# Three token mixers of a two-layer hybrid decoder on one core: another order of products, buffers and operand splits

**Profiler page.** The page is one execution under the profiler, slowest core; times in us unless marked ns, Lnnn a source line. Parts: engine busy times, 40 slices in busy tenths (PEclk is TensorE's granted clock), DMA queues, the critical chain, the costliest instruction groups (busy, mean ns, idle before and its releaser), DMA issues.

```text
span 2168.6 us, 29598 instructions
## 1 busy us (share of the span) xinstructions
PE 2017.5 (93%) x10924; PEld 1738.3 (80%) x10924; DVE 1624.8 (75%) x1873; ACT 1249.7 (58%) x1479; POOL 122.6 (6%) x124
## 2 busy tenths in 40 slices
PE   7899888989998899889979999999999999999996
PEld 7778787779998788777767878788887888878785
DVE  6657644655557657544649999899999999999996
ACT  4425324444445425324428778787777777787784
POOL 0110330000000200320000000000000000000000
PEclk9889999989999989899979999999999999999999
DMA  7324104535444233005428989899998989999893
GB/s 263 113 89 145 40 1 167 182 121 190 175 156 144 98 116 118 1 1 196 154 107 309 377 316 377 315 372 351 346 375 306 376 330 374 349 337 378 318 376 122
DMA packets 212833, 486.89 MB, mean 225 GB/s; under 512 B 10528, under 2 KB 14752, under 8 KB 212544
## 3 DMA queue, kind: packets, MB, share of 16 engines
q1 hardware_dynamic: 207936, 481.37, 61.1%
q10 hardware_dynamic: 4736, 3.40, 0.6%
HBM read 483.69 MB, written 1.05 MB: 224 GB/s over the span
## 4 chain that ended last, share of the span: by engine, by line
PE 77%; DVE 13%; issue 5%; ACT 3%; DMA 1%; POOL 1%; DVEq 0%; SPq 0%; POOLq 0%; ACTq 0%
PE bank L1192 8%; PE bank L1194 8%; PE bank L1193 8%; PE bank L1185 4%; PE bank L1187 4%; PE bank L1186 4%; DVE split L2258 2%; PE bank L905 2%; PE bank L589 2%; PE bank L590 2%; PE bank L591 2%; PE bank L1076 2%; PE bank L927 2%; PE bank L1078 2%; PE bank L1079 2%
## 5 line engine op out<-in xcount | busy, mean ns | idle before, releaser
L2258 DVE TENSOR_TENSOR split<-slab,split 128x1024 fp32r<-128x1024 f32 x672 | 799.2, 1220 | 47.9 <-ACT split L1655 28.0
L1655 ACT CAST split<-slab 128x1024 fp32r<-128x1024 f32 x672 | 697.2, 1050 | 153.3 <-PE bank L1194 93.9
L1192 PE MATMUL bank<-split 128*128 128x512 f32 x896 | 357.1, 399 | 12.4 <-DVE split L2258 12.2
L1194 PE MATMUL bank<-split 128*128 128x512 f32 x896 | 351.1, 392 | 0.0
L1193 PE MATMUL bank<-split 128*128 128x512 f32 x896 | 349.8, 390 | 0.0
L1983 DVE TENSOR_TENSOR split<-slab,split 128x1024 fp32r<-128x1024 f32 x138 | 168.1, 1224 | 145.1 <-ACT split L1534 144.4
L1534 ACT CAST split<-slab 128x1024 fp32r<-128x1024 f32 x138 | 143.9, 1049 | 191.2 <-PE bank L1036 63.2
L1192 PEld LDWEIGHTS bank<-split 128*128 128x128 f32 x896 | 168.8, 188 | 50.6 <-DVE split L2258 16.8
L1194 PEld LDWEIGHTS bank<-split 128*128 128x128 f32 x896 | 168.6, 188 | 36.5
L1193 PEld LDWEIGHTS bank<-split 128*128 128x128 f32 x896 | 169.1, 189 | 33.1
L1371 ACT CAST slab_r<-slab 128x1024 fp32r<-128x1024 f32 x100 | 103.7, 1048 | 154.2 <-PE bank L591 107.1
(11 more groups left out here) (356 smaller groups left out, 3517.8 us busy)
## 6 DMA issues: line engine op xcount, KB each, us to landing
slab<-in_moe_wg SPq DMA_DIRECT2D x112, 1024.0 KB, 7.4
slab<-in_moe_wu SPq DMA_DIRECT2D x112, 1024.0 KB, 7.5
slab<-in_moe_wd SPq DMA_DIRECT2D x112, 1024.0 KB, 7.2
slab<-in_w_in SPq DMA_DIRECT2D x32, 2048.0 KB, 7.9
slab<-in_w_branch SPq DMA_DIRECT2D x6, 2048.0 KB, 8.4
slab<-in_ffn_wg SPq DMA_DIRECT2D x5, 2048.0 KB, 7.6
slab<-in_ffn_wu SPq DMA_DIRECT2D x5, 2048.0 KB, 7.7
slab<-in_ffn_wd SPq DMA_DIRECT2D x5, 2048.0 KB, 7.8
```

The costliest lines, as they stand in the source:

```text
L1192: mm(out[:, :], e_xh[:, par, kt, :], hi[:, ws], start=kt == 0, stop=False)
L1194: m = mm(out[:, :], e_xh[:, par, kt, :], lo[:, ws], start=False, stop=kt == KT - 1)
L1655: up(copy(ring(i)[0], e_raw[h % RAW][:, (i % 2) * QUARTER:(i % 2 + 1) * QUARTER]), "m_hi")
L2258: up(TTo(lo, e_raw[h % RAW][:, (i % 2) * QUARTER:(i % 2 + 1) * QUARTER], plain(hi), ALU.subtract), "m_lo")
```

**Old kernel.**

| what | value |
|---|---|
| median of 3 runs | 2170.08 us (2169.63 to 2173.22) |
| the profiled execution: its own time, its span | 2170.51 us, 2168.6 us |
| PE busy | 2017.5 us, 93% |
| DVE busy | 1624.8 us, 75% |
| ACT busy | 1249.7 us, 58% |
| POOL busy | 122.6 us, 6% |
| mean granted clock of TensorE | 0.961 |

**Task.**

```python
for layer in range(2):
    h = rms_norm(x, norm1_w[layer])
    p_rw, p_ssm, p_ret, gate_logits = split(h @ w_in[layer])
    y_rw, v_first = rwkv7_mix(p_rw, ...)     # 8 heads of 64
    y_ssm = mamba2_mix(p_ssm, ...)           # 8 heads, state 128
    y_ret = retention_mix(p_ret, positions)  # rotates q and k first
    merged = sum(sigmoid(gate_logits[i]) * (y_i @ w_branch[layer, i])
                 for i, y_i in enumerate((y_rw, y_ssm, y_ret)))
    x = x + merged @ w_out[layer]
    h2 = rms_norm(x, norm2_w[layer])
    x = x + (swiglu(h2) if layer == 0 else moe_swiglu(h2))  # top 2 of 8
return rms_norm(x, final_norm_w)

def rwkv7_mix(p, ...):
    xm = p + (token_shift(p) - p) * mu       # r, k, v, xw, xa, xg
    ...
    kk = heads(k * k_k)
    kk = kk * rsqrt(maximum(sum(kk * kk, -1), 1e-24))
    k = k * (1 + (a - 1) * k_a)
    # layer 1: v = v + (v_first - v) * sigmoid(v0 + (v @ v_down) @ v_up)
    # state = state*w + (state @ -kk) (kk*a)^T + v k^T ;  y = state @ r
    # out = (group_norm(y) + bonus(r, k, r_k) * v) * g
```

**Change tried.** Retention's buffers move from the start of the shared area to parts that the SSM no longer uses; rotation and the turns (transposes) of the SSM's output come after the projection of retention's values. The low-rank columns, and RWKV's k and r columns, are projected among retention's products, and RWKV's v columns come last. The RWKV norm of kk is computed as exp(-0.5 ln) on ACT, where a square root on ACT and a reciprocal on DVE stood. Two elementwise products of the bonus term and a subtraction of the value residual move to POOL. The second half of gate 0 is cut into pieces that are put between steps of the RWKV core. Both halves of gate 1 use the operands of the mixer stage, straight behind the core. In the input norm each token tile's square and scaling come together. The last branch product finishes bank by bank.

```diff
--- before.py
+++ after.py
...
-MERGE_SEQ = [("gate", 1, 0), ("gate", 1, 1), ("branch", 0), ("gate", 2, 0), ("branch", 1), ("gate", 2, 1),
+MERGE_SEQ = [("branch", 0), ("gate", 2, 0), ("branch", 1), ("gate", 2, 1),
              ("branch", 2), ("out", 0), ("out", 1)]
 NM = 4 * len(MERGE_SEQ)
 MIX_SEQ = [("xbc", 0), ("xbc", 1), ("z",), ("rqk", 0), ("rqk", 1), ("rv",), ("rg",), ("lora",), ("rwk",), ("rwr",),
-           ("rwv",), ("gate", 0, 0), ("gate", 0, 1)]
+           ("rwv",), ("gate", 0, 0), ("gate", 0, 1), ("gate", 1, 0), ("gate", 1, 1)]
...
-        r_raw = area(0, 2048).rearrange("p (c t) -> p c t", c=8)
...
-        r_kv = area(36, 512).rearrange("p (c n) -> p c n", c=CT)
-        r_y = area(38, 1024).rearrange("p (t n) -> p t n", t=TT)
-        r_sq = area(42, 512)
+        r_raw = area(16.25, 2048).rearrange("p (c t) -> p c t", c=8)
...
         w_raw = area(0, 14 * 257).rearrange("p (c t) -> p c t", c=14)
+        w_rawv = area(62, 4 * 257).rearrange("p (c t) -> p c t", c=4)
+        w_d = area(66.25, 512).rearrange("p (c t) -> p c t", c=2)
...
@@ -720,7 +728,6 @@
                            start=True, stop=True)
                 full(m, ("yo", l))
                 query_keys(l, 3)
...
             def retention(l):
+                tiles(l, ("rv", l), [("rv", l, tt) for tt in range(TT)], "rv", 0)
                 for j in range(4):
                     need(pe, "qraw", l, j + 1)
                     b = open_bank(pe, "A", ("rot", l, j), "rot_used", l, j + 1)
                     full(mm(b[:, :], cst("swap"), r_raw[:, 2 * j:2 * j + 2, :], start=True, stop=True), ("rot", l, j))
-                tiles(l, ("rv", l), [("rv", l, tt) for tt in range(TT)], "rv", 0)
+                turn_y(l, 1, s_y, "yssm", 0)
                 tiles(l, ("rg", l), [("rg", l, tt) for tt in range(TT)], "rgate", 0)
                 need(pe, "qkT", l, 4)
...
                                    r_qk[64 * q:64 * q + 64, i, tt * P:(tt + 1) * P], start=True, stop=True)
                         full(m, ("sc", l, tt, q))
+                pairs(l, ("lora", l), [(("rw", l, 0), "rw_raw", 1)])
                 b = open_bank(pe, "A", ("kt", l), "kz", l, 1)
                 for c in range(CT):
                     m = tr(b[:, c * P:(c + 1) * P], r_qk[:, 4 + c, 0:P], ident)
                 full(m, ("kt", l))
+                rwkv_in(l, 0, 0)
                 need(pe, "kz", l, 1)
                 need(pe, "rv", l, 2)
                 b = open_bank(pe, "A", ("kv", l), "kvbd", l, 2)
...
                     full(m, ("ry", l, tt))
-                pairs(l, ("lora", l), [(("rw", l, 0), "rw_raw", 1)])
+                rwkv_in(l, 0, 1)
...
+                rwkv_in(l, 1, 0)
                 turn_y(l, 2, r_y, "yret", 0)
-            def rwkv_in(l, s):
-                pairs(l, (("rwk", "rwr", "rwv")[s], l),
-                      [(("rw", l, 1 + 2 * s + j), "rw_raw", 2 + 2 * s + j) for j in range(2)])
...
+                if j == 0:
+                    half_used[0] = use_slab((("rwk", "rwr", "rwv")[s], l))
...
+                name = ("gate", l, 0, half, tt)
+                if quarters[0] == 0:
+                    if tt == 0:
+                        half_used[0] = use_slab(("gate", l, 0, half))
+                    open_bank(pe, "G", name, "gsig", l, 2 * half + tt + 1)
+                n0, b = Q_MIX[l] + mixed_at[0], psum[where[name][0]]
+                for q in quarters:
                     m = row_quarter(b, l, n0 + q, q, tt)
                     if tt:
                         up(m, "q_used")
+                if quarters[-1] < 3:
+                    return
...
+            def gate_both(l, half, pool):
+                n_slab = use_slab(("gate", l, 1, half))
+                names = [("gate", l, 1, half, tt) for tt in range(TT)]
+                bs = [open_bank(pe, pool, name, "gsig", l, 4 + 2 * half + tt + 1) for tt, name in enumerate(names)]
+                for q in range(4):
+                    n = mixed(l)
+                    for tt in range(TT):
+                        m = row_quarter(bs[tt], l, n, q, tt)
+                    up(m, "q_used")
+                for name in names:
+                    full_once_used(name, n)
+                mix_spent(n_slab, n)
...
             def rwkv(l):
-                for s in (1, 2):
-                    rwkv_in(l, s)
+                rwkv_in(l, 1, 1)
...
+                rwkv_in(l, 2, 0)
+                need(pe, "kksq", l, 1)
+                for j in range(2):
+                    b = open_bank(pe, "A", ("kks", l, j), "kksum", l, j + 1)
+                    full(mm(b[:, :], cst("headones"), w_sq[:, 2 * j:2 * j + 2, :], start=True, stop=True),
+                         ("kks", l, j))
...
                         m = mm(b[:, tt * T:(tt + 1) * T], w_lw[:, tt, c * P:(c + 1) * P], cst("ucent"),
                                start=True, stop=True)
                     full(m, ("cum", l, c))
-                need(pe, "kksq", l, 1)
-                for j in range(2):
...
-                    full(mm(b[:, :], cst("headones"), w_sq[:, 2 * j:2 * j + 2, :], start=True, stop=True),
-                         ("kks", l, j))
-                gate(l, 0, 0, 0)
+                rwkv_in(l, 2, 1)
...
+                    v_down_of(l)
                 need(pe, "ar", l, 2)
                 need(pe, "kb", l, 2)
                 core(l, 0)
                 core(l, 1)
-                gate(l, 0, 1, 1)
             def rows(l):
...
+                    if l and tt == 0 and h == 1:
+                        v_up_of(l)
                     if tt == 0 and h == 3:
...
+                    gate_rows(l, 1, 1, (0,))
                 for g in range(2):
...
                     b = open_bank(pe, "A", ("X0", l, tt, g), "Xi", l, 2 * tt + g + 1)
                     for i in range(4):
                         m = tr(b[:, i * P:(i + 1) * P], w_XT[:, 4 * g + i, :], ident)
                     full(m, ("X0", l, tt, g))
+                if tt:
+                    gate_rows(l, 1, 1, (1, 2, 3))
...
+                if tt == 0:
+                    gate_rows(l, 1, 0, (0,))
...
                 if tt == 0:
-                    gate(l, 0, 1, 0)
+                    gate_rows(l, 1, 0, (1,))
...
             def merge(l):
+                gate_both(l, 0, "A")
+                turn_y(l, 0, w_o, "yrw", 0)
+                gate_both(l, 1, "G")
                 for m, key in enumerate(MERGE_SEQ):
...
                     x_ready(act, n, tt)
                     up(A(xn[:, tt, :], X[:, tt, :], ACT.Square, accum_out=ss[:, tt:tt + 1]), "sumsq")
-                for tt in range(TT):
                     need(act, "rstd", n, tt + 1)
                     up(mul(xn[:, tt, :], X[:, tt, :], rs[:, tt:tt + 1]), "xn")
...
+                up(A(w_sq, w_sq, ACT.Ln), "kkln")
+                own(act, "kkln")
+                up(A(w_sq, w_sq, ACT.Exp, scale=-0.5), "kkr")
                 for c in range(CT):
                     b = bank(act, ("cum", l, c))
                     up(A(w_e1[:, c], b[:, :].rearrange("p (t s n) -> p t s n", t=TT, s=2), ACT.Exp), "e1")
...
-                need(act, "kkmax", l, 2)
-                up(A(w_sq, w_sq, ACT.Sqrt), "kkr")
...
                         b = bank(act, ("mT", l, j))
                         up(copy(x_h[:, 2 * j:2 * j + 2, :], b[:, :].rearrange("p (c t) -> p c t", c=2)), "mh")
+                sigmoids(0, (0, 1, 2, 3))
+                highs(l, 56)
                 for j in range(4):
                     up(copy(x_h[:, 2 * j:2 * j + 2, :], plain(m_h[:, 2 * j:2 * j + 2, :])), "xh")
-                sigmoids(0, (0, 1, 2))
+                highs(l, NX)
+                turn_y(l, 0)
+                branch_high(0)
...
+                for j in range(3):
                     tile_pair(j)
-                    if j > 1:
-                        lows(l, 36 + 2 * j)
+                own(dve, "xm")
+                step(TTo(kk, k, over(col(l, "kk", 0, 4), T), ALU.mult))
+                up(TTo(sq, kk, kk, ALU.mult), "kksq")
                 for tt in range(TT):
                     b = bank(dve, ("lw", l, tt))
                     up(TTo(w_lw[:, tt, :], b[:, :], row("w0"), ALU.add), "lwz")
-                tile_pair(5)
-                lows(l, 45)
...
                 tmp = w_k
                 step(STT(tmp, w_a, -1.0, over(col(l, "ka", 0, 4), T), ALU.add, ALU.mult))
-                step(STT(c1024(k), c1024(tmp), 1.0, c1024(k), ALU.add, ALU.mult))
+                up(STT(c1024(k), c1024(tmp), 1.0, c1024(k), ALU.add, ALU.mult), "kfin")
+                own(dve, "kfin")
+                lows(l, 42)
                 for j in range(2):
                     b = bank(dve, ("kks", l, j))
                     up(TS(sq[:, 2 * j:2 * j + 2, :], b[:, :].rearrange("p (c t) -> p c t", c=2), 1e-24, None, ALU.max),
-                       "kkmax")
+                       "kksum")
+                lows(l, 44)
                 need(dve, "kkr", l, 1)
-                step(V.reciprocal(c1024(sq), c1024(sq)))
```

(87 more changed lines are left out.)

167 lines of the change are left out of this document (92 added, 75 removed).

**Outcome.** Run time went down by 0.57%.

The changed kernel takes 2159.33 us (median of 5 runs, 2157.23 to 2161.91) against 2171.23 us before: a ratio of 0.9943, interval 0.9931 to 0.9954. It is faster, by 12 us, where 34 us were forecast and 2159 us was the upper bound.

A forecast was written before the change was run, and what follows sets the result against it. The prediction took PE to bound the mixers, through waits for DVE chains and a lowered clock. From 2170 us it took off 32 for waits and 10 for clock, and added 8 for costs: 2136 us, range 2110 to 2159.

The forecast's parts named there:

- Ahead of the core: Before the RWKV core PE waits 6.8 us for DVE's kk chain; dropping the reciprocal and moving products to POOL saves 5 us.
- The second chunk of the core: PE waits 3.3 us for masks at each core chunk's start; gate 0 pieces in the second chunk save 5 us.
- The first gate of the merging: Merge's first gate waits 4.7 us for operands; gate 1 from the mixer's own operands needs none, saving 4 us.
- The rotation: In the mixers, the rotation's 2.2 us of PE waiting and small waits beside it go, saving 3 us.
- Layer 1 like layer 0: Mixer waits removed: 17 us in layer 0 and an estimated 15 us in layer 1, 32 us in all.
- The clock: Low-clock mixer stretches lose 13.5 us per layer; fewer PE stops win back about 5 us per layer, 10 in all.
- 8 us given back: Extra splits on ACT and DVE in the core, late POOL products and the input norm's second tile cost 8 us.
- The rival forecast: Pieces and splits delay all 24 core level steps about a microsecond each; with late POOL products about 2178 us; slower: 0.05.

**Why the prediction was wrong.**

The forecast was 2136 us with a range of 2110 to 2159; measured were 2159.33 us, a gain of 12 us instead of 34. The direction was right, the size was not. The main cause of the shortfall is a wait that the change made and the sum didn't have: PE now comes to the second pair of RWKV's k columns while DVE has yet to make the low parts of their weights, because in its program they stand behind retention's output normalisation. PE stands still there for 5.1 us in each layer. With two of these subtractions put ahead of that normalisation, and nothing else changed, the kernel took 2143.13 us, 16.2 us less; the stages ahead of the RWKV cores were shorter by 7.3 us in layer 0 and 8.8 us in layer 1.

The steps of the sum, one by one:

- **Ahead of the core, 5 us per layer, from a shorter chain of operations on kk.** The reciprocal of 6.55 us went and so did PE's 6.8 us of waiting in front of layer 0's core. But 3.3 us of waiting came back a little earlier in each layer, in gate 0's first half: the elementwise products moved to POOL stretched two DVE operations from 1.22 to 3.43 and 2.91 us. The forecast had named late POOL products, but not that they slow DVE down. And in layer 1 there had been 0.7 us to win at that place, not 6.8: the value residual's products and the gate tile stood there already. With the POOL products left out the kernel took 2145.65 us, 13.7 us less, 7.8 us of it in the stages where the stretching was.
- **The second chunk of the core, 5 us per layer, by pieces of gate 0 in PE's waits for the masks.** Right in layer 0: these waits went from 5.2 to 1.1 us, and the clock there from 0.88 to 1.00. In layer 1 they also fell, by 4.1 us, but its core stage didn't get shorter (below).
- **The first gate of the merging, 4 us, as it takes the mixers' own operands.** The waits of 4.7 us in layer 0 and 3.4 us in layer 1 went, and 1.4 us came at the first branch product in each layer, which leaves 3.3 and 2.0 us. At the end of the merging PE then waits 1.5 us longer than before in each layer, as DVE splits one more quarter before it merges the last branch. So 1.8 and 0.5 us are left, less than half of what was forecast.
- **The rotation, 3 us.** The row was misread. Its 2.2 us stood at the turns of retention's k for the state (L753), behind the scores. Rotation and the turns of the SSM's output waited 1.7 and 4.2 us, and all of these went. More was won here than forecast, and new waits for low parts, 2.0 us and the 5.1 us of the main cause, used it up.
- **Layer 1 like layer 0, 15 against 17 us.** This step failed most plainly, and the forecast had no rows of layer 1 for it: with its 5 us of clock layer 1's mixers were to give 20 us, and gave 3.0, while layer 0's gave 18.0 of 22. The main cause took 8.8 us of it, the smaller wait ahead of the core was 0.7 instead of 6.8 us, and the core's stage took 127.3 us after 127.5. There PE's waits fell by 1.8 us only (4.8 in layer 0) and its busy time rose by 1.5 us (it fell by 4.8 in layer 0). Layer 1 has the value residual, whose second product now lies inside the core with 6.0 us of waiting (4.3 before, at the turns of v). With that put back the wait was 2.2 us but the kernel only 1.9 us faster, within the noise, so it is a small part. The core's stage ran at a clock of 0.89, where four kernels with edits ahead of it (the earlier splits, the norm's old order, both, the POOL products left out) took 120 to 122 us at 0.92 or 0.93 for the same work; why is not known.
- **The clock, 10 us won back.** The mean stayed 0.961. Layer 0's mixers rose from 0.94 to 0.96, layer 1's stayed at 0.93, and the stages around the norms fell (0.86 to 0.80, 0.71 to 0.50, 0.80 to 0.75). Fewer stops aren't the same as a higher clock.
- **8 us given back, for extra splits in the core, late POOL products and the input norm's order.** The wait for the k pair's low parts was not among them. The extra splits were not tried alone; layer 0's core got 9.6 us shorter with them in it. The stages around the norms gave back 8.4 us, but with the norm's old order put back only 1.7 us of that returned in them. In whole times that order was worth 2.5 us (the new order alone, in the kernel before), 10.9 us (the old order in the changed kernel, 7.2 us of it in layer 1's core, which it doesn't touch) or 5.1 us (with the k pair's splits moved as well). Its price, and what else slowed these stages, isn't settled.

These costs don't add up one by one: the old norm order and the earlier splits together gave 21.3 us (2138.08 us), not 10.9 + 16.2. That is nearly as much as the 23 us by which the forecast missed, but it doesn't make the sum right, as the shares by layer and by step don't fit it. The rival forecast, that the pieces of gate products delay the core's chain in all its steps, was not seen: layer 0's core with the pieces took 109.8 us, against 119.3 us with two whole tiles, and layer 1's 127.3 against 127.5 us.

**What to carry to other kernels.**

When products are moved to where an engine waits, follow their operands back too: the engine that prepares them must do so ahead of its own next wait, or the new place is only a new wait. Gains read from one layer hold for another only after its own waits are read at the same place. In this kernel a product moved to POOL wasn't free for DVE, as both read SBUF; look what DVE does at the same time, and who waits for that. And before a few us in one stage are laid to an edit, look how far that stage moves between two executions of the same program.

**What the runs showed of the hardware.**

- A DVE operation of 128x1024 with two SBUF operands takes 1.22 us alone and 2.91 to 3.43 us when it starts during a POOL product of the same size; it ends 1.1 us after the POOL product. A DVE operation of 128x4 takes 0.17 us alone and 2.38 us when it starts 0.04 us behind a POOL subtraction of 2.40 us: it ends with it. The Trainium skill, in "SBUF — State Buffer", section "Who interferes with whom", describes the shared port pair as an exclusive lock; the ends in this trace agree.
- The same instructions of layer 1's core took 112 us of PE's busy time at a granted clock of 0.89 in four kernels, and 106 to 108 us at 0.92 to 0.93 in four others with edits in the work ahead of them. Delays of 1.1 and 3.2 us ahead of layer 1 changed nothing. Layer 0's core took 109.8 us in one execution and 114.2 us in another of the same instructions.
- Removing 5.1 us of waiting gave 7.3 and 8.8 us. Behind that stop PE had run at its lower level (1.2 GHz, 0.21 us from product to product instead of 0.12 us) for almost 4 us; the rest of the gain is less busy time of PE elsewhere in the stage, at a clock of 0.96 instead of 0.94 and 0.93.
